# Moving two small matmuls of an expert-routing step one weight chunk earlier in TensorE's order

### What is the reference?

```python
def chunk(xc):                       # xc: tokens x 2048, normalised
    q = (xc @ w_query).reshape(PEER_CHUNK, PEER_HEADS, 2, PEER_KEY_DIM // 2)
    s = jnp.einsum('chpk,pnk->chpn', q, sub_keys)
    s1, i1 = lax.top_k(s[:, :, 0], PEER_TOPK)          # 16 of 128 keys, twice
    s2, i2 = lax.top_k(s[:, :, 1], PEER_TOPK)
    cand = (s1[..., :, None] + s2[..., None, :]).reshape(PEER_CHUNK, PEER_HEADS, PEER_TOPK * PEER_TOPK)
    sc, ci = lax.top_k(cand, PEER_TOPK)
    e = take(i1, ci // PEER_TOPK) * PEER_N_KEYS + take(i2, ci % PEER_TOPK)   # expert numbers
    g = jax.nn.softmax(sc, axis=-1)                                          # gates
    a = jax.nn.gelu(jnp.einsum('cd,chkd->chk', xc, expert_u[e]))
    return jnp.einsum('chk,chkd->cd', (g * a), expert_v[e])
```

### Which lines change?

E0 moves from behind chunk j = 5 of wave 1 to behind j = 4, and G0 from behind j = 6 to behind j = 5. Nothing else is touched: the waits inside `by_choice`, the order on the other engines and all semaphores' values stay.

```diff
                 elif j == 1:
                     key_scores(0)
+                elif j == 4:
+                    by_choice("E0", ev["e_spread"], 0, e_wide)
                 elif j == 5:
-                    by_choice("E0", ev["e_spread"], 0, e_wide)
-                elif j == 6:
                     by_choice("G0", ev["g_wide_ready"], 0, g_wide)
```

### What did one profiled run look like?

The page is one execution under the profiler, slowest core; times in us unless marked ns, Lnnn a source line. Parts: engine busy times, 40 slices in busy tenths (PEclk is TensorE's granted clock), DMA queues, the critical chain, the costliest instruction groups (busy, mean ns, idle before and its releaser), DMA issues.

```text
span 642.0 us, 5903 instructions; the slowest of 8 cores (633.0 to 642.0 us)
## 1 busy us (share of the span) xinstructions
PE 458.8 (71%) x2418; PEld 210.4 (33%) x2418; DVE 218.5 (34%) x307; ACT 125.5 (20%) x220; POOL 57.6 (9%) x69
## 2 busy tenths in 40 slices
PE   2779984999999989765566655772866656565655
PEld 1446552665655556420010002221322212121211
DVE  4412222633349066540000001147442433334343
ACT  5312123232265065420000003001100000000000
POOL 1330000000000050000000003020111111111110
PEclk9889998889999988985656557555565655655656
DMA  8999999999999959999999999989999999999994
GB/s 241 309 319 339 325 332 337 340 336 328 341 326 329 332 197 300 333 338 335 331 333 335 336 339 336 336 278 303 335 329 342 336 332 324 343 337 338 329 341 166
DMA packets 26667, 205.71 MB, mean 320 GB/s; under 512 B 4240, under 2 KB 5136, under 8 KB 6032
## 3 DMA queue, kind: packets, MB, share of 16 engines
q1 hardware_dynamic: 21888, 138.23, 64.9%
q0 software_dynamic: 4752, 67.11, 31.4%
HBM read 205.06 MB, written 0.26 MB: 320 GB/s over the span
## 4 chain that ended last, share of the span: by engine, by line
DMA 48%; PE 34%; DVE 9%; SPq 4%; issue 2%; ACT 2%; POOL 0%; DVEq 0%; POOLq 0%; ACTq 0%
DMA w_slot<-in_weights 29%; DMA uv_slot<-in_experts,expert 19%; PE kv L952 11%; PE kv L957 6%; DVE junk L914 4%; PE side L936 3%; PE kv L1231 3%; PE mid L1084 2%; PE mid L1241 2%; PE mid L972 2%; SPq L308 2%; SPq L311 1%; DVE w_lo L630 1%; PE kv L936 1%; ACT w_hi L426 1%
## 5 line engine op out<-in xcount | busy, mean ns | idle before, releaser
L914 DVE CUSTOM_DVE_ANT_0 junk<-uv_slot,kv 128x2048 f32<-128x2048 f32 x32 | 73.2, 2287 | 116.0 <-DMA uv_slot<-in_experts,expert 104.2
L630 DVE TENSOR_TENSOR w_lo<-w_slot,w_hi 128x1024 fp32r<-128x1024 f32 x64 | 76.9, 1222 | 101.7 <-ACT w_hi L426 101.4
L952 PE MATMUL kv<-w_hi,tok_hi 128*128 128x512 f32 (+1 forms) x192 | 67.9, 437 | 30.3 <-ACT w_hi L426 23.3
L426 ACT ACTIVATE w_hi<-w_slot 128x1024 fp32r<-128x1024 f32 x64 | 66.3, 1054 | 107.4 <-DMA w_slot<-in_weights 90.5
L952 PE MATMUL kv<-w_hi,tok_lo 128*128 128x512 f32 (+1 forms) x192 | 64.5, 419 | 0.0
L1241 PE MATMUL mid<-uv_slot,z 128*32 128x512 f32 x256 | 61.5, 1055 | 1.3 <-ACT z L613 1.3
L957 PE MATMUL kv<-w_lo,tok_hi 128*128 128x512 f32 (+1 forms) x192 | 58.7, 416 | 3.0 <-DVE w_lo L630 2.9
L1231 PE MATMUL kv<-xp,sel_high 96*128 96x512 f32 x64 | 31.2, 634 | 39.2 <-DVE dot L914 39.2
L952 PEld LDWEIGHTS kv<-w_hi,tok_hi 128*128 128x128 f32 (+1 forms) x192 | 36.0, 198 | 58.8 <-issue 40.9
L1231 PE MATMUL kv<-xp,sel_low 96*128 96x512 f32 x64 | 32.3, 654 | 31.0 <-DVE dot L914 31.0
L384 POOL DMA_INDIRECT uv_slot<-in_experts,expert x31 | 29.4, 949 | 181.0 <-PE mid L1241 146.4
(11 more groups left out here) (204 smaller groups left out, 288.0 us busy)
## 6 DMA issues: line engine op xcount, KB each, us to landing
w_slot<-in_weights SPq DMA_DIRECT2D x128, 1024.0 KB, 18.9
hid<-in_hid SPq DMA_DIRECT2D x4, 544.0 KB, 11.4
uv_slot<-in_experts,expert POOLq DMA_INDIRECT x31, 24.7
gain<-in_gain SPq DMA_DIRECT2D x1, 256.0 KB, 14.6
h_own<-in_h_own SPq DMA_DIRECT2D x1, 256.0 KB, 14.7
out_h<-out_sb SPq DMA_DIRECT2D x1, 256.0 KB, 2.0
rpb<-in_rpb SPq DMA_DIRECT2D x1, 224.0 KB, 14.8
alibi<-in_distance SPq DMA_DIRECT2D x1, 136.0 KB, 8.9
```

The costliest lines, as they stand in the source:

```text
L426: act.activation(w_hi[i % SPLITS][:], w_slot[n % RING][:, first:first + 1024], ACT.Copy).then_inc(ev["hi_ready"], 1)
L630: dve.tensor_tensor(w_lo[i % SPLITS][:], w_slot[n % RING][:, first:first + 1024], w_hi[i % SPLITS][:].bitcast(F32), ALU.subtract).then_inc ...
L914: dve.tensor_tensor_reduce(junk[:], uv_of(i)[:, 0:D], kv[:], 1.0, 0.0, ALU.mult, ALU.add, dot[:, i:i + 1]).then_inc(ev["dot_done"], 1)
L952: pe.matmul(kv[0:size, base + 512 * h:base + 512 * (h + 1)], tok[:, k, first:first + size], hi[:, 512 * h:512 * (h + 1)], start=k == 0 and ...
```

### What were the times without the change?

| | |
|---|---|
| time, median of 3 runs | 644.52 us (644.22 to 646.31) |
| profiled execution: span of the slowest core (core 0) | 642.0 us; no other time of it is listed |
| spans of the eight cores | 633.0 to 642.0 us |
| PE busy, DVE busy, ACT busy, POOL busy | 71%, 34%, 20%, 9% |
| bytes moved by one core's DMA engines | 205.7 MB, mean 320 GB/s |
| of them the weights' queue, the gathers' queue | 138.2 MB, 67.1 MB |

### What was predicted before the run?

Transfers bound the kernel, a gather queue behind an idle hole. Gain 2.3 us (2.0 shared, 2.75 unshared), other edits zero: span 642.0 to 639.7, plus 2.5 to the median gives 642.2 us; range 641.2 to 644.6.

### Did it help?

Change in run time: -0.34%.

The changed kernel takes 641.5 us (median of 20 runs) against 644.25 us for the kernel before in the same rounds; the ratio is 0.9966, with a 95% interval of 0.9949 to 0.9982. By the ratio that is 2.2 us less. Two later comparisons on other chips gave 0.9972 (0.9945 to 1.0000) and 0.9971 (0.9944 to 0.9999). The profiled run took 641.44 us with a longest span of 639.6, a difference of 1.8 us and not 2.5; the forecast is not touched by this, since it takes the gain from the same base.

A forecast was written before the change was run, and what follows sets the result against it.

The forecast's parts named there:

- The place of E0 sets gather 0, and gather 0 the hole: On TensorE, E0 waits 2.9 us for its place, not data; moving it brings gather 0 forward 2.86 us into the hole.
- The cover of the new wait: On TensorE behind chunk 4, E0 waits some 0.2 us for e_wide; 0.4 us spare before chunk 5's data, so no cost.
- What the hole is worth: DMA engines' idle time between last weights and first gather: filling it gains 2.0 to 2.75 us, taken as 2.3.
- the upper end: Core 0's hole counted alone, no idle bandwidth used by other cores: gain 2.75 us.
- the shared end: All cores share what idle ones leave: 2.5 us of missing transfers times 0.80, gain 2.0 us.
- The second stretch: Behind the hole, where VectorE routes wave 1: ten microseconds of transfers run at 284 GB/s instead of 336.
- Rival A: Hole partly open: gather 0's bytes come 3 us after issue, not 1.9; gain 1.2 us, 643.3 us; chance 0.30.
- Rival C: Early gathers delay chunk 7 and so gather 5; slower, at worst +3.4 us, 647.9 us; chance 0.06.
- L: Lateness of chunk 7 when gathers share the engines with the last weights: bounds nothing to 12.5 us, 2.5 us taken.
- The reserve: Gather queue before gather 5: its bytes come at 455.6 us, queue dry at about 462.4, so 6.8 us in hand.
- The term for weights: In the time to empty the five-gather queue: at most 0.7 MB of weights still to move.
- The term for the slow stretch: In the time to empty the five-gather queue: ten microseconds at 284 GB/s, the rest at 336.

The follow-up runs named there:

- e0_only: Changed kernel with G0 left behind chunk 6, so that only E0 moves; ratio to the kernel before 0.9967.
- e0_at7: Changed kernel with E0 and G0 both behind chunk 7; ratio to the kernel before 1.0108, 7.0 us slower.
- e0_at3: Changed kernel with E0 behind chunk 3 instead of chunk 4; ratio to the kernel before 0.9968.
- early_route: Changed kernel with wave 0's queries turned before chunk 0 of wave 1, scored behind it, E0 and G0 behind chunks 3 and 4; 0.9995, repeated (_b) 0.9981 of kernel before.
- plain0: Changed kernel with gather 0 replaced by a plain load of equal size, issued once chunk 3 of wave 1 is used; ratio to the kernel before 1.0109.
- fill6: Changed kernel with 6 extra dot products on VectorE ahead of dot 0; ratio to the kernel before 1.0157.
- fill2_b: Changed kernel with 2 extra dot products on VectorE ahead of dot 0, beside the changed kernel; ratio to the kernel before 0.9995, median 643.9 us.
- early_held: Same edit as early_route, but gather 0 held until chunk 4 of wave 1 is used; ratio to the kernel before 0.9936, median 640.3 us.

### Why was the prediction right, and where its steps were off?

*The place of E0 sets gather 0, and gather 0 the hole.* Right: E0 had waited for its place and not for data, e0_only has the whole gain by its point value, and e0_at7 moves the time the other way. Gather 0 moved by 2.5 us against chunk 4 (forecast 2.86), less where e_wide is later than on core 0. The time fell by 2.2 us, against 2.3 forecast.

*The cover of the new wait.* The forecast was 0.2 us of wait on core 0, with 0.4 us to spare. Core 0 waited for nothing, but on core 2 it was 1.3 us and on core 4 0.8, beyond the spare time, and chunk 5 followed late. The conclusion held all the same, for a reason that lies further on: TensorE waits for the landing of chunk 7 anyway. In e0_at3 even 3.8 us are not seen in the time.

*What the hole is worth.* The total came out better than its parts, and that is in part luck. The prediction had 2.0 to 2.75 us from the hole and nothing from elsewhere. In the profiles the first stretch gave 1.6 us (2.48 to 0.90; 1.2 to 1.3 in the two later traces), the stretch behind it 0.6 (1.20 to 0.62; 0.05 to 0.5 in the later ones). For core 0 alone the prediction had its hole of 2.75 us covered; in the profile after it is 3.2 us long. So the upper end, nothing shared, does not fit that core, and the shared end does: its end moved though its own hole had not shrunk. It is one execution, so this is likely and not shown. The second stretch was taken as fixed, "where VectorE routes wave 1" at 284 GB/s. It isn't: routing ran as before in early_route, where this stretch misses next to nothing. The slow stretch goes roughly with the idle before it (2.60 us behind a hole of 7.2, 1.20 behind 2.5, 0.6 to 1.15 behind 0.9 to 1.25). What makes it slow wasn't found.

*Rival A* came true in part: with a latency of 1.9 us the hole would be nearly closed, but core 0 still idles from 426 to 430 us. Its gather 0, issued at 427.26, shows in the share only near 430, 2.7 us later. Over the eight cores the first packet of gather 0 starts 2.4 us after its issue before and 2.6 after, at most 4.0 (core 3); that the engines are still busy with weights makes little difference in the mean.

*Rival C and L.* The prediction took L = 2.5 us; measured on the changed kernel 0.5 us in the mean (from 8.55 to 9.08) and 2.1 at most (core 2, from 8.12 to 10.26). The mechanism is real. plain0 shows the two queues side by side, and chunk 7 some 12 us late. The Trainium skill (page "DMA: Bandwidth & Descriptors", section "Queues, rings and completion order") has each engine take turns between its queues; the trace agrees, with one of the last weight packets every 1.2 us where one weight packet and one gather packet in turn take 1.16. C does not fall away by that rule, as the prediction had said: the turns make the chunk late by the weight packets that the engine furthest behind still has when gathers begin.

*The reserve* is the step that missed. The prediction had 6.8 us before a second hole opens: 34.9 us for the queue of five gathers, less 28.1 from gather 0 to gather 5. By the times it is 2 to 3 us in fill6 and 1.5 to 2.7 in fill2_b. The 28.1 was right, 28.2 in the changed kernel. The 34.9 was not: from the first packet of the five gathers to their last it takes 33.2 us in the mean. The term for weights was too large, since only 0.16 MB of them is left when the first gather's bytes come and not up to 0.7, so 0.5 us and not 2.1. The term for the slow stretch, 1.6 us, was about right (33.2 less 31.2 us for 10.5 MB at 336 GB/s, less 0.5, leaves 1.5). That makes 5.0 us and still not 2. The rest lies in counting the queue as full up to its last byte. When gather 5 is issued, the packets of the five gathers run on for 7.7 us in the changed kernel, 6.1 in early_held, 3.9 in fill2_b and 2.1 in early_route_b; in the same order -0.19, -0.03, 0.83 and 2.74 us are missing. So bytes go missing while there is still a queue in the mean. The cores differ, from 1.8 to 5.7 us in fill2_b, and the first packet of gather 5 takes 1.6 to 3.1 us from its issue when the engines have nothing else (fill6); how much each of the two takes wasn't separated. The step did not matter for the change itself, whose dry stretch misses nothing; it decided early_route, where I expected a gain and got none.

### What carries over to other kernels?

In a kernel bound by transfers, look for the hole where one stream of them ends and the next can't yet begin, follow its first transfer back to the instruction that released it, and ask whether that one waited for data or for its place in an engine's order. Before you pull a stream further ahead, count what it will push back: the last transfers of the old stream share the engines with it, and what hangs on them releases the refills. Here that made a best place: 28 to 30 us from gather 0 to gather 5 leave neither hole large, 25 open the first and 35 the second.

### What did the runs show of the hardware that was not expected?

Behind an idle stretch the engines read as fully busy and yet move less: 284 GB/s on core 0 of the kernel before, 260 on core 2 of e0_at7, against 336, for some 10 us. With weights and gathers overlapping without a gap, in early_route, this is all but absent. And while the last weights of core 0 trail off, from 426 to 430 us in the changed kernel, the windows of 1 us give a share of 0.39, 0.34, 0.27 and 0.21: it reads as if most of its 16 engines had finished and stood idle while a few still brought chunk 7. Then, with gathers on the engines, each of the last weight packets waits its turn: 7 of them, 0.06 MB, held TensorE up for 7.2 us in plain0.
